# Attention with exponentials two jobs ahead and the division one step later

### Which function is being tuned?

```python
def _swa_attention(q, k, v, sinks, rel_bias):        # window of 128 keys, blocks of 128 queries
    logits = jnp.einsum('bnqhgd,bnkhd->bnhgqk', q, kb) * (HEAD_DIM ** -0.5) + bias
    logits = jnp.where(valid, logits, NEG)
    p = jax.nn.softmax(jnp.concatenate([logits, sink], axis=-1), axis=-1)[..., :-1]
    o = jnp.einsum('bnhgqk,bnkhd->bnqhgd', p, vb)
...
def _fox_attention(q, k, v, log_f):                  # all keys up to the query
    F = jnp.cumsum(log_f, axis=1)
    s = jnp.einsum('bqhd,bkhd->bhqk', qi, k) * (HEAD_DIM ** -0.5) + Fi[..., :, None] - F[:, :, None, :]
    p = jax.nn.softmax(jnp.where(kpos <= qpos, s, NEG), axis=-1)
    o = jnp.einsum('bhqk,bkhd->bqhd', p, v)
```

### What was edited?

ScalarE computes the exponential of job j+2 in step j, where it was j+3, and its start-up does two jobs in place of three. VectorE divides job j-1 in step j, ahead of its copy for job j+1; before it divided job j after that copy. The division of a pair's last job follows behind its last step. Maxima, scores and all buffers stay as they are.

```diff
+    AHEAD_E = 2
...
             def pair(i, last):
                 for j in range(NJ):
-                    run(i, last, j, (exp, AHEAD_S), (copy, 1))
+                    run(i, last, j, (exp, AHEAD_E), (copy, 1))
...
-            for j in range(AHEAD_S):
+            for j in range(AHEAD_E):
                 exp(0, j)
             copy(0, 0)
...
             def pair(i, last):
                 for j in range(NJ):
-                    run(i, last, j, (maximum, AHEAD_S), (denominator, 0), (negate, AHEAD_S), (invert, 0),
-                        (copy, 1), (divide, 0))
+                    run(i, last, j, (maximum, AHEAD_S), (denominator, 0), (negate, AHEAD_S), (invert, 0))
+                    if j:
+                        divide(i, j - 1)
+                    run(i, last, j, (copy, 1))
+                divide(i, NJ - 1)
```

### What did one profiled run look like?

The page is one execution under the profiler, slowest core; times in us unless marked ns, Lnnn a source line. Parts: engine busy times, 40 slices in busy tenths (PEclk is TensorE's granted clock), DMA queues, the critical chain, the costliest instruction groups (busy, mean ns, idle before and its releaser), DMA issues.

```text
span 3576.0 us, 49451 instructions
## 1 busy us (share of the span) xinstructions
PE 3332.3 (93%) x17307; PEld 2838.3 (79%) x17307; DVE 2558.7 (72%) x4990; ACT 1194.1 (33%) x2314; POOL 1856.5 (52%) x1087
## 2 busy tenths in 40 slices
PE   4999988888979997999999979999999999999997
PEld 3888766777868887888888868888888888888885
DVE  4111046653259998988988788888888888888888
ACT  3112135541132223666666522222222222222222
POOL 2991000003124434333333377777777877877876
PEclk8999989999999999999999989999999999999998
DMA  5443210013222212666666688888888888888886
GB/s 192 130 127 104 82 48 13 12 54 107 117 84 81 85 67 98 220 224 243 227 214 238 225 285 263 272 265 267 262 268 273 263 268 259 278 263 260 273 263 208
DMA packets 406217, 668.76 MB, mean 187 GB/s; under 512 B 217888, under 2 KB 269160, under 8 KB 403312
## 3 DMA queue, kind: packets, MB, share of 16 engines
q1 hardware_dynamic: 325040, 371.35, 32.3%
q0 software_dynamic: 78656, 286.30, 24.5%
q10 hardware_dynamic: 2304, 8.39, 0.6%
HBM read 567.35 MB, written 97.55 MB: 186 GB/s over the span
## 4 chain that ended last, share of the span: by engine, by line
PE 44%; DVE 10%; DMA 4%; ACT 1%; POOL 1%; issue 0%; SPq 0%; DVEq 0%; ACTq 0%; POOLq 0%
PE psum L2142 10%; PE psum L2143 10%; PE psum L2144 10%; PE psum L366 4%; PE psum L365 4%; PE psum L364 4%; DMA g_row<-in_expert_down,rows_of 4%; DVE g_hot L1838 3%; DVE g_hot L1817 2%; DVE g_hot L1821 2%; DVE g_row L1828 2%; PE psum L1298 1%; POOL ga_downT_lo L1290 1%; PE psum L1299 1%; PE psum L1300 1%; PE psum L1779 1%
## 5 line engine op out<-in xcount | busy, mean ns | idle before, releaser
L2142 PE MATMUL psum<-e_u_hi,e_w_hi 128*128 128x512 f32 x1536 | 600.3, 391 | 22.0 <-POOL e_w_lo L2366 16.0
L2143 PE MATMUL psum<-e_u_lo,e_w_hi 128*128 128x512 f32 x1536 | 599.7, 390 | 0.0
L2144 PE MATMUL psum<-e_u_hi,e_w_lo 128*128 128x512 f32 x1536 | 598.9, 390 | 0.0
L2248 DVE SCALAR_TENSOR_TENSOR acc<-e_row,e_row_weights,acc 128x1024 f32<-128x1024 f32 x256 | 478.1, 1868 | 19.9 <-DMA e_row<-in_expert_up,rows_of 12.0
L2232 DVE TENSOR_TENSOR acc<-acc,psum 128x512 f32<-128x512 f32 x508 | 337.7, 681 | 164.4 <-PE psum L2144 163.4
L2373 POOL TENSOR_TENSOR e_u_lo<-e_up,e_u_hi 128x1024 fp32r<-128x1024 f32 x128 | 387.2, 3025 | 53.3 <-ACT e_u_hi L2172 52.8
L2360 POOL DMA_INDIRECT e_row<-in_expert_up,rows_of x256 | 330.1, 1290 | 64.6 <-issue 53.4
L2142 PEld LDWEIGHTS psum<-e_u_hi,e_w_hi 128*128 128x128 f32 x1536 | 289.6, 189 | 81.4 <-POOL e_w_lo L2366 16.2
L2172 ACT ACTIVATE e_u_hi<-e_up 128x1024 fp32r<-128x1024 f32 x128 | 135.9, 1062 | 643.8 <-DMA e_up<-in_expert_up 419.6
L2144 PEld LDWEIGHTS psum<-e_u_hi,e_w_lo 128*128 128x128 f32 x1536 | 289.3, 188 | 60.7
L2143 PEld LDWEIGHTS psum<-e_u_lo,e_w_hi 128*128 128x128 f32 x1536 | 289.5, 188 | 58.3
(11 more groups left out here) (281 smaller groups left out, 8024.5 us busy)
## 6 DMA issues: line engine op xcount, KB each, us to landing
e_up<-in_expert_up SPq DMA_DIRECT2D x128, 512.0 KB, 5.8
gate_table<-g_table SPq DMA_DIRECT2D x12, 4096.0 KB, 13.3
e_table<-gate_table SPq DMA_DIRECT2D x128, 384.0 KB, 7.2
e_left<-gelus_ahead SPq DMA_DIRECT2D x76, 384.0 KB, 7.1
e_left<-in_expert_downT SPq DMA_DIRECT2D x51, 512.0 KB, 4.7
ga_downT<-in_expert_downT SPq DMA_DIRECT2D x49, 512.0 KB, 4.2
gelus_ahead<-ga_gelu SPq DMA_DIRECT2D x48, 384.0 KB, 2.6
pw_raw<-in_w_in SPq DMA_DIRECT2D x34, 512.0 KB, 3.8
```

Of the source, the lines that this page charges most:

```text
L2142: nc.tensor.matmul(to, W_hi[:, q, rows], U_hi[:, q, cols], start=c == mine[0], stop=False)
L2143: nc.tensor.matmul(to, W_hi[:, q, rows], U_lo[:, q, cols], start=False, stop=False)
L2144: mm = nc.tensor.matmul(to, W_lo[:, q, rows], U_hi[:, q, cols], start=False, stop=c == mine[-1])
L2248: nc.vector.scalar_tensor_tensor(out=mine, in0=ring[r][:], scalar=weights[:, k:k + 1], in1=mine, op0=ALU.mult, op1=ALU.add).then_inc(r_use ...
```

### What were the times without the change?

| | before |
|---|---|
| median of three runs | 3577.2 us (3575.11 to 3578.56) |
| profiled execution, time | 3577.78 us |
| its span | 3576.0 us |
| mean granted TensorE clock | 0.968 of full |
| PE busy in the span | 93% |
| DVE busy | 72% |
| ACT busy | 33% |

### Did it help?

The kernel needs nearly the same time, 0.43% less.

| | before | after |
|---|---|---|
| median, six runs of each | 3577.48 us | 3563.6 us |
| ratio, 95% interval | | 0.9957 [0.9945, 0.9969] |
| profiled execution, span | 3576.0 us | 3557.3 us |
| attention, first scores to first transposes of mixing | 487.5 to 780.6 us, 293.1 long | 489.6 to 761.3 us, 271.7 long |

A forecast was written before the change was run, and what follows sets the result against it. Window jobs in attention were taken as bound by TensorE's wait for ScalarE's copy, with VectorE near its limit next. Between gains of 11.5 and 22.7 us it took 17 us off 3577 us: 3560 us, range 3550 to 3572 us.

The forecast's parts named there:

- The main cause: Window jobs: ScalarE's copy stands behind an exponential awaiting its same-step maximum; weighing waits 27.5 us, 0.71 us per two jobs.
- The division: Window jobs: after the change VectorE no longer ends each step on a wait for the weighing; no separate size given.
- VectorE as the next limit: Attention: VectorE, 4.44 of 5 us busy at its fullest, would hold two window jobs at 2.8 us, leaving 11.5 us gain.
- The wait behind the staging of queries: Staging holds ScalarE 2.12 us once in each of three pairs; the 1.76 us wait after it stays.
- The sum: Attention: 17 us gain, taken between the two bounds, reaching the kernel's end whole.
- bounds of 11.5 and 22.7: Window jobs' gain: 11.5 us if VectorE limits, at most 22.7 us if TensorE's 0.71 us wait goes in 32 periods.
- The clock: Granted clock falls to half in one stretch; each such drop is worth some 3 us either way, none counted.
- The other side that was named: Wait only moves to TensorE's transposes, one exponential less in stock, VectorE filling the rest; stays 3577 us; within 0.2% 0.15.

### Why was the prediction right, and where it erred?

**The main cause: right.** The prediction said that ScalarE's copy of turned weights stood behind an exponential that waited for a maximum of the same step, and that TensorE's weighing waited for that copy. That is what the trace of before shows, in the window jobs (start us, us, engine, line, work, [idle before <-releaser]):

```profile
617.91 0.65 PE L787 MATMUL psum<-k_staged,q_staged 128*128 128x256 f32 x2
...
618.40 0.38 PE L803 MATMUL psum<-ident,at_scores 128*128 128x128 f32 x2
...
618.77 0.42 DVE L885 CUSTOM_DVE_ANT_0 at_scores<-psum,at_band 128x256 f32<-128x256 f32 x1 [0.19 <-PE psum L787]
...
619.48 0.51 ACT L836 ACTIVATE at_scores<-at_scores,at_negmax 128x256 f32<-128x256 f32 x1 [1.44 <-DVE at_negmax L895]
...
620.18 0.36 ACT L844 ACTIVATE at_pT<-psum 128x256 f32<-128x256 f32 x1
```

The weights for the copy at 620.18 were turned by 618.78 (618.40 and 0.38 us). ScalarE stood idle for 1.44 us, until 619.48, ahead of the exponential in front of that copy, whose maximum began only at 618.77. The weighing that needed the copy began at 620.59. The change took 13.9 us off the median of 3577.48 us (ratio 0.9957 [0.9945, 0.9969]). The cause is ScalarE's order, and two kernels show it separately. With the exponentials two jobs ahead and the division in its old place the ratio was 0.9947 [0.9930, 0.9963]. With only ScalarE's copy put ahead of the exponential, still three jobs ahead, it was 0.9942 [0.9925, 0.9958]. In the trace TensorE's 27.5 us of waiting for that copy disappear, and two window jobs take 2.76 us in place of 3.17. The Trainium skill says on the page "TensorE: Matmul & The Clock Gate", section "Architectural detail: the array is 16× 32×32, not 1× 128×128", that ScalarE's and VectorE's queues are strictly first in, first out. By that rule a copy whose data lie ready can't pass a waiting exponential. This case agrees: in the rows the copy stayed behind the exponential for 1.40 us after its data were there, and with the two stages exchanged in the program TensorE's waiting for ScalarE's copies fell from 27.5 to 5.1 us.

**The loop, not TensorE's idle time as such.** With four extra transposes put into TensorE's wait, in the kernel before, two window jobs still took 3.17 us and the ratio was 1.0003 [0.9994, 1.0013]. The wait on the busiest engine was here the mark of a loop of dependencies through other engines: copy, weighing, scores, maximum, exponential, copy. The change took the exponential out of it.

**The division: wrong.** The prediction counted it as part of the relief that VectorE no longer ends each step on a wait for the weighing. With the later division alone that wait did fall, from 31.4 to 0.4 us, but VectorE waited for scores instead, and the ratio was 0.9997 [0.9988, 1.0007], nothing. In the full change the division rather stands in the way: it lies in the new loop of weighing, scores, maximum, division, VectorE's copy and weighing, and TensorE waits 12.3 us for that copy. With the exponentials two ahead and the division left behind the copy two jobs took 2.58 us in the trace, and attention 268.9 us against 271.7 and 271.5 in two traces of the full change. That this is faster in the total is not shown, as the intervals of the timed runs overlap.

**VectorE as the next limit: near the measured period by luck.** The prediction took VectorE's fullest stretch, 4.44 of 5 us busy, and made of it a floor of 2.8 us for two jobs. The period was 2.76 us, but VectorE was not full then: it was busy 2.39 us of it and waited 0.32 us for scores. The share was wrongly read: 5 us are no whole number of periods, and the stretch (625 to 630 us) was not that of the 3.17 us (617.42 to 620.59). Over three whole periods before (620.59 to 629.65 us) VectorE was busy 7.34 of 9.06 us, which is 2.4 us for two jobs. With the division behind the copy the same work went into 2.58 us, VectorE busy for 2.41 of it. So VectorE does come near its limit there, at some 2.4 us and not at 2.8; the 2.76 us came from a chain.

**The wait behind the staging of queries: wrong, small.** While ScalarE stages the next queries (2.12 us, once in each of three pairs) its other work stands still. The prediction let the wait of 1.76 us that TensorE had behind this stand. After the change TensorE's transposes waited 0.50 us there for the exponential, and 1.5 us in all three pairs together.

**The sum: 17 us forecast, 13.9 measured.** TensorE's idle time in attention fell by 12.8 us, at the lower side between the prediction's bounds of 11.5 and 22.7; 32 periods that are 3.17 - 2.76 = 0.41 us shorter would give 13.1 us. That 17 us came so near is partly luck, as the lower of the two bounds between which it was taken rested on the misread share. A second set of four runs of the change gave a ratio of 0.9951 [0.9935, 0.9968], some 17.5 us.

**The clock: counted as nothing, and not what the gain hangs on.** The prediction had read one stretch at half clock. The trace of before had three places at lower clock in attention behind 500 us. In the first two profiles TensorE's busy time there also fell by 7.2 us, with these places gone, and a second trace of each kernel repeated the clock, 0.97 before and 1.00 after. The gain does not hang on this: the kernel with the later division alone, and the one with extra transposes in TensorE's wait, had 0.99 in one trace each and were no faster, and the two kernels with the whole gain had the same 0.99. The mean clock over the whole execution, known for every timed run, says so too: 0.967 to 0.969 in ten runs with the later division alone and no gain, 0.967 to 0.968 in four runs with the exponentials two ahead alone and the whole gain. How many us of the full change's own time the clock gave stays open.

**The other side that was named** was that the wait would only move to TensorE's transposes, for lack of finished exponentials. It came to those same three waits, 1.5 us in all.

### What carries over to other kernels?

Where the busiest engine waits a fixed time in every period, follow the loop around once, and ask of each engine in it whether an instruction stands in front that waits for something younger than what the loop needs. Exchanging two stages on that engine was worth as much here as a shorter lead. Before an instruction is moved because its engine waits at it, see whether that wait is in the loop: VectorE's maximum was in it, but its 31.4 us of waiting ahead of the division were not, and cost nothing here.

### What was not expected of the hardware?

The granted clock fell to half behind waits of TensorE of at most 1.89 us, at the seams between two pairs of heads, and longer waits at such seams left it whole. Before, around a wait of 1.89 us that ended at 567.96 (columns: stretch, length; busy us and count of instructions of TensorE, its weight loads, VectorE, ScalarE and GpSimd; granted clock, DMA share, GB/s):

```profile
565.00:570.00 5.00, 3.11 (x17) 2.17 (x16) 2.91 (x11) 2.63 (x4) 0.00 (x0) 0.95 0.01 2
570.00:575.00 5.00, 4.92 (x16) 3.48 (x15) 2.12 (x6) 2.51 (x6) 0.00 (x0) 0.50 0.00 0
```

After, around a wait of 2.19 us that ended at 634.05, one seam later:

```profile
630.00:635.00 5.00, 2.81 (x18) 1.89 (x16) 2.40 (x9) 2.80 (x6) 0.00 (x0) 1.00 0.01 3
635.00:640.00 5.00, 5.00 (x33) 3.96 (x31) 3.12 (x9) 2.33 (x5) 0.00 (x0) 1.00 0.00 0
```

So the length of the last wait does not tell whether the clock falls. The window jobs were thinner before than after: in the second pair of heads TensorE was busy 14.0 of 20 us from 610 to 630 us before, and 16.7 of 20 us from 605 to 625 us after. That alone does not explain it. In the kernel with four extra transposes in TensorE's waits it was busy 16.9 of 20 us from 610 to 630 us, and at the seam that followed the clock fell all the same, to 0.82 from 640 to 645 us and 0.84 from 645 to 650 us. The cause stays open.
